# A state space branch beside attention: the doublings of two batches interleaved, instead of one batch after the other

## The chip, the cores and the metric

The kernel runs on the eight cores of one Trainium2 chip, one sequence of the batch on each. All cores run the same program and don't exchange data. The time is device time in microseconds of the slowest core. Engines: TensorE (PE), its weight loads (PEld), VectorE (DVE), ScalarE (ACT), GpSimd (POOL) and SyncE (SP), which here only issues DMAs.

## The reference

One layer: x of 4,096 x 1,024 is normalised and projected, and three branches follow: a state space branch (S5), an attention with latent projections (8 heads), and an attention over 256 memory rows. Their outputs are gated, projected, merged, normalised and added to x. What matters here is the state space branch, over 32 groups of 16 channels with 64 complex states, in both directions:

```python
def s5_direction(u_g, lam_re, lam_im, log_dt, b_re, b_im, c_re, c_im, reverse):
    ...
    bu_re = jnp.einsum('blgp,gnp->blgn', u_g, bb_re)
    bu_im = jnp.einsum('blgp,gnp->blgn', u_g, bb_im)
    ...
    _, _, s_re, s_im = lax.associative_scan(
        _complex_linear_combine, (a_re_t, a_im_t, bu_re, bu_im), reverse=reverse, axis=1)
    return jnp.einsum('blgn,gpn->blgp', s_re, c_re) - jnp.einsum('blgn,gpn->blgp', s_im, c_im)
```

The branch's output goes through d_skip * u + y, a gelu and a gated linear layer.

## The kernel before

Three stages, with a barrier between them. Stage a (to about 350 us) projects x and writes Q, K, V and u to DRAM. Stage n (to about 948 us) computes attention for the first three of eight strips of 512 queries, and beside it the whole state space branch but for its last layer. Stage m does the other strips beside the dense work.

**Attention in stage n.** There are 128 x 3 = 384 steps. In step n PE issues the scores of step n + 1 (two matmuls, L1409), then side work, then the values of step n - 1 (eight matmuls, L1423). ACT does one exponential of 128 x 1,024 in each step (L1375), from two pairs of PSUM banks in turn. After 16 steps (one head of one strip) ACT copies the sums (L1383), and DVE divides them (L1394, L1396).

**Side work and its clock.** s_groups (L795) is a list of groups of PE's side work, each with a length in units. A unit is the piece between two yields of s_pe. s_quota (L827) hands out 662 units evenly over the steps from 20 on, 662 / 362 = 1.83 a step. The other engines follow the same clock: `yield S_U[kind, b, n]` in s_dve, s_act and s_sp means that what follows is issued when the quota has reached the end of that group. Within each engine's queue the order is the written one.

**A batch** b of 16 is two groups of channels in two directions. In the order of its data:
- Tables: GB (parts 0 and 1) and CA (parts 2 and 3), each 128 x 1,024 or 1,056. `first` on DVE (L969) and `second` on POOL (L901; for every fourth table POOL does both products, L900) multiply in f32, `total` on DVE (L980) adds. tw2 has two buffers: `second(n)` waits for `total(n - 2)`.
- `g`: PE transposes GB into bank 7 (L1170), ACT copies it to GBT (L1091), twice.
- `f`, `k`: PE makes taps in bank 7 (L1194 to L1197), ACT copies them to Kev (L1099, L1102), SP spreads them into W with 16 DMAs.
- `e`, called ends: PE multiplies U (loaded by SP, three buffers) with GBT into bank 5 or 6, by the parity of b (L1212).
- `l`, levels 0 to 6, the doublings: DVE multiplies the bank with powers into e (L988, two buffers), PE adds shifted copies of e to the same bank (L1224, L1225).
- ACT copies the bank to Sb (L1109), `y` in two halves: PE multiplies W with U and CA with Sb into bank 7 (L1248 to L1256), DVE adds dcol * U and writes yv (L993). The second half waits for yv of the first.
- gelu: square on ACT (L1116), two products on POOL (gw, L947, L949), tanh on ACT (L1121), `doubled` on DVE (L1000), store on SP.

Within a batch's 38 units the groups stand in this order, b - 1 being the batch whose outputs are made and b + 1 the one whose tables are used:

```text
l0 g(b+1) l1 g(b+1) l2 y(b-1) l3 y(b-1) l4 f(b+1) l5 k(b+1) l6 e(b+1)
```

with 2 units for an l, 3 for g, f and k, 4 for y and e. Bank 7 is used by g, g, y, y, f, k in turn. POOL also issues the DMAs that convert weights (L908), some three per batch, ahead of the batch's products.

Of the kernel before, what the change touches and what calls it, by code (L numbers as in the profile page):

```python
# [834 lines left out]
def s_sp(k, t):  # L835
    sp = k.sp

    def inputs(b):

        if b >= 3:  # L840
            sp.wait_ge(k.v_y.s, 2 * (b - 2))
        for ji in range(8):
            k.d_U[b % 3].up(sp.dma_start(out=t.U[b % 3][ji * 16:(ji + 1) * 16], in_=k.ud[ji, b * 32:(b + 1) * 32].rearrange("(g c) j k -> c g (j k)", c=16)), 16)
# [24 lines left out]
    sp.wait_ge(k.d_y.s, k.d_y.n)  # L868

# [21 lines left out]
def s_pool(k, t):  # L891
    pool = k.pool

    def second(n):
# [4 lines left out]
        if n % 4 == 0:  # L899
            k.q_tw.up(pool.tensor_tensor(out=t.twp[:], in0=T1, in1=m1, op=ALU.mult))  # L900
# [24 lines left out]
    for b in range(NB + 1):  # L925
# [3 lines left out]
        if b == NB:  # L929
# [28 lines left out]
def s_dve(k, t):  # L958
# [12 lines left out]
    def total(n):  # L971
        b, part = divmod(n, 4)
# [42 lines left out]
    yield S_U["e", 0, 0]  # L1015
    for b in range(NB + 1):
# [64 lines left out]
def s_act(k, t):  # L1081
# [3 lines left out]
    def gt(b, hf):  # L1085
# [3 lines left out]
        if b >= 2:  # L1089
            a.wait_ge(k.p_h.s, 8 * (b - 2) + 1)  # L1090
# [34 lines left out]
    yield from taps(0, "f")  # L1125
    yield from taps(0, "k")
    for b in range(NB + 1):
        if b < NB:
            if b + 1 < NB:
                yield from gt(b + 1, 0)  # L1130
                yield from gt(b + 1, 1)
# [954 lines left out]
```

## Time and profile before

| | us |
|---|---|
| median of 3 runs (2322.81 to 2407.72) | 2323.61 |
| the profiled execution | 2341.31 |
| its span, slowest core (4) | 2339.0 |
| spans of the eight cores | 2295.5 to 2339.0 |

The profiled execution is 17.7 us longer than the median. The page gives busy times, shares of the span, and a chain of work that ended last; that chain is cut at the barrier behind stage n, so for stage n one reads the windows (busy time of each engine in a stretch), the waits (who waited for whom), the instructions of a line (minimum, median and maximum of their durations) and the timeline. A busy time includes time in which an instruction has started and is held up.

### The profile page before, as it was taken

Reading aid. Unit: us, or ns where it says so; the run is one execution under the profiler, and the core shown is the slowest. Engines: PE = TensorE matmul, PEld = TensorE weight load, DVE = VectorE, ACT = ScalarE, POOL = GpSimd, SP = SyncE. Lnnn points to the kernel's source line nnn. Section 1 sums busy time; section 2 is a strip of 40 time slices with the busy share of each in tenths; the row PEclk is TensorE's granted clock in tenths of the full one; section 3 lists DMA queues with packets and bytes.
Section 4 is the critical chain, followed back from the end, with each engine's and each line's share of the span. In section 5 each row is a group of like instructions: output and inputs, shape, how many; then the busy total and the mean of one; then the engine's idle time right before and its main releaser. Section 6 shows DMA issues by size and latency. Waiting matters only on the chain.

```text
span 2339.0 us, 53339 instructions; the slowest of 8 cores (2295.5 to 2339.0 us)
## 1 busy us (share of the span) xinstructions
PE 2057.1 (88%) x17768; PEld 1131.7 (48%) x17768; DVE 1094.9 (47%) x1746; ACT 1554.6 (66%) x2148; POOL 716.9 (31%) x590
## 2 busy tenths in 40 slices
PE   1788866787878788899999999999999999999997
PEld 0444433454555455455555555555555554444443
DVE  4677756888888772131231133123113313434343
ACT  2556527786788798787787787788777875323232
POOL 2666515565666541001201110120111012131313
PEclk9778778998999899999999999999999999999999
DMA  6497545656766573843453363355336334444433
GB/s 111 121 162 204 129 124 121 111 101 105 131 114 112 108 129 87 245 144 99 134 162 99 109 190 96 95 146 151 98 108 188 98 95 133 120 149 127 139 111 102
DMA packets 241716, 298.69 MB, mean 128 GB/s; under 512 B 129136, under 2 KB 169200, under 8 KB 234736
## 3 DMA queue, kind: packets, MB, share of 16 engines
q1 hardware_dynamic: 186224, 257.54, 40.9%
q0 software_dynamic: 55232, 37.75, 9.8%
q8 instruction: 155, 2.54, 0.5%
q14 instruction: 105, 0.86, 0.1%
HBM read 260.28 MB, written 64.82 MB: 139 GB/s over the span
## 4 chain that ended last, share of the span: by engine, by line
PE 52%; DMA 2%; DVE 2%; issue 1%; POOL 1%; SPq 1%; ACT 0%; DVEq 0%; POOLq 0%; ACTq 0%
PE psp L1865 22%; PE psp L1409 11%; PE psp L1905 7%; PE psp L1423 6%; PE psp L1914 4%; DMA att<-Qd 2%; PE psp L1871 1%; DVE actT L1698 1%; PE psp L1877 1%; DVE ygm L1696 1%; PE psp L1898 1%; POOL mergedT L1767 0%; DMA out<-ot 0%; SPq L1551 0%; DVE mtb L1713 0%
## 5 line engine op out<-in xcount | busy, mean ns | idle before, releaser
L1375 ACT ACTIVATE att<-psp 128x1024 bf16<-128x1024 f32 x1024 | 1040.3, 1026 | 313.1 <-PE psp L1409 302.6
L1865 PE MATMUL psp<-hTc,wr 128*128 128x512 bf16 x2560 | 663.1, 380 | 8.7 <-DVE actT L1693 4.7
L1409 PE MATMUL psp<-att 96*128 96x512 bf16 x2048 | 628.8, 388 | 40.2 <-DMA att<-Qd 19.8
L1423 PEld LDWEIGHTS psp<-att 128*128 128x128 bf16 x8192 | 384.3, 99 | 181.3 <-issue 28.7
L1423 PE MATMUL psp<-att 128*128 128x65 bf16 x8192 | 427.3, 196 | 5.1 <-ACT Oraw L1383 4.2
L1865 PEld LDWEIGHTS psp<-hTc,wr 128*128 128x128 bf16 x2560 | 247.4, 97 | 306.7 <-issue 14.3
L1762 POOL TENSOR_TENSOR mt<-mt,mtb 128x512 f32<-128x512 f32 x64 | 81.1, 1267 | 838.3 <-DVE mtb L1713 838.3
L1713 DVE SCALAR_TENSOR_TENSOR mtb<-th,psp 128x512 f32<-128x512 bf16 x128 | 88.0, 688 | 360.2 <-PE psp L1905 338.9
L1630 ACT ACTIVATE th<-psp,bgh 128x512 bf16<-128x512 f32 x192 | 131.4, 684 | 139.2 <-PE psp L1865 139.2
L1905 PE MATMUL psp<-actT,wbr 128*128 128x512 bf16 x768 | 210.4, 378 | 4.9 <-DVE actT L1698 4.9
L988 DVE TENSOR_TENSOR e<-psp,spw 128x1024 bf16<-128x1024 f32 x112 | 136.5, 1219 | 63.6 <-PE psp L1225 39.0
L1409 PEld LDWEIGHTS psp<-att 96*128 96x128 bf16 x2048 | 135.9, 100 | 51.6 <-issue 50.0
L1673 DVE SCALAR_TENSOR_TENSOR actT<-tz,psp 128x512 bf16<-128x512 bf16 x96 | 66.0, 687 | 175.3 <-ACT tz L1618 175.3
L1713 DVE SCALAR_TENSOR_TENSOR mt<-th,psp 128x512 f32<-128x512 bf16 x64 | 44.0, 688 | 181.7 <-PE psp L1905 180.1
L1914 PE MATMUL psp<-wo,mergedT 128*128 128x512 bf16 x512 | 123.5, 378 | 6.1 <-POOL mergedT L1767 6.1
L1767 POOL TENSOR_TENSOR mergedT<-mt,mtb 128x512 bf16<-128x512 f32 x64 | 82.1, 1282 | 150.9 <-DVE mtb L1713 150.1
L1905 PEld LDWEIGHTS psp<-actT,wbr 128*128 128x128 bf16 x768 | 74.3, 97 | 97.2 <-issue 6.3
L221 POOL TENSOR_SCALAR hb<-xt,sx 128x1024 bf16<-128x1024 f32 x24 | 68.2, 2844 | 104.8 <-DVE sx L403 104.8
L1722 DVE TENSOR_TENSOR ot<-psp,gpost 128x512 f32<-128x512 f32 x64 | 43.9, 691 | 107.5 <-ACT junko L1638 95.4
L901 POOL TENSOR_TENSOR tw<-Q,cimD 128x1056 f32<-128x1056 f32 x32 | 89.1, 2798 | 16.2 <-DVE GB L980 16.2
L901 POOL TENSOR_TENSOR tw<-P,bim 128x1024 f32<-128x1024 f32 x32 | 71.4, 2235 | 63.3 <-DVE CA L980 63.3
L1618 ACT ACTIVATE tz<-psp 128x512 bf16<-128x512 f32 x96 | 57.0, 594 | 40.9 <-PE psp L1865 40.7
(266 smaller groups left out, 2598.8 us busy)
## 6 DMA issues: line engine op xcount, KB each, us to landing
wr<-wsc SPq DMA_DIRECT2D x320, 256.0 KB, 2.8
att<-Vd SPq DMA_DIRECT2D x64, 520.0 KB, 6.0
att<-Kd SPq DMA_DIRECT2D x64, 512.0 KB, 5.3
xr<-x SPq DMA_DIRECT2D x32, 512.0 KB, 4.8
out<-ot POOLq DMA_DIRECT2D x32, 512.0 KB, 6.2
xt<-x SPq DMA_DIRECT2D x24, 512.0 KB, 6.2
wsc<-w_in POOLq DMA_DIRECT2D x40, 256.0 KB, 7.8
hTd<-att SPq DMA_DIRECT2D x8, 1024.0 KB, 5.2
```

Source lines behind the costliest of these rows:

```text
L901: k.q_tw.up(pool.tensor_tensor(out=t.tw2[n % 2][:, :, 0:E], in0=T2, in1=m2, op=ALU.mult))
L988: k.v_e.up(tt(out=t.e[(7 * b + l) % 2][:], in0=X, in1=pw, op=ALU.mult))
L1375: k.a_exp.up(k.act.activation(out=k.ta.PT[n % 3], in_=k.PSP[n % 2][:, :], func=AF.Exp, scale=QSCALE))
L1409: inst = pe.matmul(k.PS[2 * (n % 2) + i], lhsT=t.KT[qi % 2][0:96, kt * 128:(kt + 1) * 128], rhs=t.QT[qi % 2][0:96, :], start=True, stop=True)
L1423: inst = pe.matmul(k.PS[4][:, j * 65:(j + 1) * 65], lhsT=t.PT[n % 3][:, i * 512 + j * 128:i * 512 + (j + 1) * 128], rhs=t.VA[qi % 2][:, 2 ...
L1630: k.a_gate.up(a.activation(out=t.th[x % 3][:], in_=pb(kd, n), func=AF.Tanh, bias=t.bgh[:, b * 8 + m:b * 8 + m + 1], scale=0.5))
L1713: k.v_gate.up(stt(out=dst[:], in0=t.th[x % 3][:], scalar=1.0, in1=pb(kd, n), op0=ALU.add, op1=ALU.mult))
L1762: k.q_add.up(pool.tensor_tensor(out=t.mt[m % 2][:], in0=t.mt[m % 2][:], in1=t.mt2[0][:], op=ALU.add))
L1767: k.q_add.up(pool.tensor_tensor(out=t.mergedT[:, m, :], in0=t.mt[m % 2][:], in1=t.mt2[1][:], op=ALU.add))
L1865: inst = pe.matmul(out, lhsT=t.wr[w % W_RING][:, kk, :], rhs=hT[:, kk, :], start=(kk == 0), stop=(kk == 7))
L1905: inst = pe.matmul(out, lhsT=t.wbr[:, b, kk, m * 128:(m + 1) * 128], rhs=t.actT[:, b, kk, :], start=(kk == 0), stop=(kk == 3))
L1914: inst = pe.matmul(out, lhsT=t.mergedT[:, kk, ti * 128:(ti + 1) * 128], rhs=t.wo[:, kk, hf * 512:(hf + 1) * 512], start=(kk == 0), stop=(k ...
```

## The change

The levels of two batches alternate. In iteration p of s_groups stand, for batch p, ends, levels 0 to 2 and its taps; for batch p - 1, levels 3 to 6; for batch p - 2, the outputs; for batch p + 1, the transposes:

```text
l3(p-1) e(p) g(p+1) l0(p) g(p+1) l4(p-1) y(p-2) l1(p) y(p-2) l5(p-1) f(p) l2(p) l6(p-1) k(p)
```

The loops of DVE, ACT and POOL follow, with 18 iterations for 17. Tables are made in another order (T_ORDER): GB of batch p + 2 and CA of batch p + 1 in iteration p; the fourth table that POOL multiplies alone is now a CA. U has four buffers. The semaphore p_h becomes two, one for each parity of the batch, and e takes its buffer by the place of the level in the list (S_L). Taps come one batch later than before against the transposes, outputs one batch later against ends. The semaphore v_mh is merged into v_BB, and d_wb in stage m reuses d_hTs.

```diff
-    g = [("g", 0, 0, 3), ("g", 0, 1, 3), ("f", 0, 0, 3), ("k", 0, 0, 3), ("e", 0, 0, 4)]
-    for b in range(NB):
-        nxt, prv = b + 1 < NB, b >= 1
-        for lv in range(7):
-            g += [("l", b, lv, 2)]
-            if lv < 2 and nxt:
-                g += [("g", b + 1, lv, 3)]
-            if lv in (2, 3) and prv:
-                g += [("y", b - 1, lv - 2, 4)]
-            if lv == 4 and nxt:
-                g += [("f", b + 1, 0, 3)]
-            if lv == 5 and nxt:
-                g += [("k", b + 1, 0, 3)]
-            if lv == 6 and nxt:
-                g += [("e", b + 1, 0, 4)]
+    g = [("g", 0, 0, 3), ("g", 0, 1, 3)]
+    for p in range(NB + 1):
+        a, b, nxt, prv = p < NB, p >= 1, p + 1 < NB, p >= 2
+        if b:
+            g += [("l", p - 1, 3, 2)]
+        if a:
+            g += [("e", p, 0, 4)]
+        if nxt:
+            g += [("g", p + 1, 0, 3)]
+        if a:
+            g += [("l", p, 0, 2)]
+        if nxt:
+            g += [("g", p + 1, 1, 3)]
+        if b:
+            g += [("l", p - 1, 4, 2)]
+        if prv:
+            g += [("y", p - 2, 0, 4)]
+        if a:
+            g += [("l", p, 1, 2)]
+        if prv:
+            g += [("y", p - 2, 1, 4)]
+        if b:
+            g += [("l", p - 1, 5, 2)]
+        if a:
+            g += [("f", p, 0, 3), ("l", p, 2, 2)]
+        if b:
+            g += [("l", p - 1, 6, 2)]
+        if a:
+            g += [("k", p, 0, 3)]
...
+S_L = {(b, n): i for i, (b, n) in enumerate((b, n) for kd, b, n, u in S_GROUPS if kd == "l")}
...
-    for b in range(3):
+    for b in range(4):
         inputs(b)
...
-    ev += [(S_U["y", b - 3, 1] + 6, 2, b) for b in range(3, NB)]
+    ev += [(S_U["y", b - 4, 1] + 6, 2, b) for b in range(4, NB)]
...
+T_ORDER = [(b, d) for b in range(2) for d in range(2)]
+for _b in range(NB):
+    T_ORDER += [(_b, 2), (_b, 3)]
+    if _b + 2 < NB:
+        T_ORDER += [(_b + 2, 0), (_b + 2, 1)]
+T_N = {x: n for n, x in enumerate(T_ORDER)}
...
-    b, part = divmod(n, 4)
+    b, part = T_ORDER[n]
...
-        v.wait_ge(k.p_h.s, 8 * b + l + 1)
+        v.wait_ge(k.p_h[b % 2].s, 8 * (b // 2) + l + 1)
...
-    yield S_U["e", 0, 0]
-    for b in range(NB + 1):
-        if b < NB:
-            nxt, more, prv = b + 1 < NB, b + 2 < NB, b >= 1
-            level(b, 0)
-            if nxt:
-                first(4 * b + 6)
-            yield S_U["l", b, 0]
-            level(b, 1)
-            if nxt:
-                total(4 * b + 6)
-            yield S_U["l", b, 1]
-            level(b, 2)
-            if nxt:
-                first(4 * b + 7)
-            yield S_U["l", b, 2]
-            level(b, 3)
-            if b >= 2:
-                doubled(b - 2)
-            if nxt:
-                total(4 * b + 7)
-            if prv:
-                yield S_U["y", b - 1, 0]
-                y(b - 1, 0)
-            yield S_U["l", b, 3]
-            level(b, 4)
-            if more:
-                first(4 * b + 8)
-            if prv:
-                yield S_U["y", b - 1, 1]
-                y(b - 1, 1)
-            yield S_U["l", b, 4]
-            level(b, 5)
-            if more:
-                total(4 * b + 8)
-            yield S_U["l", b, 5]
-            level(b, 6)
-            if more:
-                first(4 * b + 9)
-                total(4 * b + 9)
-            if nxt:
-                yield S_U["e", b + 1, 0]
-        else:
-            for gi in range(2):
-                yield S_U["y", b - 1, gi]
-                if gi == 0:
-                    doubled(b - 2)
-                y(b - 1, gi)
+    for p in range(NB + 2):
+        a, o, nxt, more, prv = p < NB, 1 <= p <= NB, p + 1 < NB, p + 2 < NB, p >= 2
+        if a:
+            yield S_U["e", p, 0]
+            level(p, 0)
+        if o:
+            yield S_U["l", p - 1, 3]
+            level(p - 1, 4)
+        if more:
+            first(4 * p + 6)
+            total(4 * p + 6)
+        if a:
+            yield S_U["l", p, 0]
+            level(p, 1)
+        if more:
+            first(4 * p + 7)
+        if o:
+            yield S_U["l", p - 1, 4]
+            level(p - 1, 5)
+        if more:
+            total(4 * p + 7)
+        if p >= 3:
+            doubled(p - 3)
+        if prv:
+            yield S_U["y", p - 2, 0]
+            y(p - 2, 0)
+        if a:
+            yield S_U["l", p, 1]
+            level(p, 2)
+        if more:
+            first(4 * p + 8)
+        if prv:
+            yield S_U["y", p - 2, 1]
+            y(p - 2, 1)
+        if o:
+            yield S_U["l", p - 1, 5]
+            level(p - 1, 6)
+        if more:
+            total(4 * p + 8)
+        if a:
+            yield S_U["l", p, 2]
+            level(p, 3)
+        if more:
+            first(4 * p + 9)
+            total(4 * p + 9)
+        elif nxt:
+
+            for n in (4 * p + 6, 4 * p + 7):
+                first(n)
+                total(n)
...
+    for p in range(NB + 2):
+        if p < NB + 1:
+            if p + 1 < NB:
+                yield from gt(p + 1, 0)
+                yield from gt(p + 1, 1)
+            if p >= 2:
+                yield from square(p - 2)
+            if p < NB:
+                yield from taps(p, "f")
+            if p >= 1:
+                yield from states(p - 1)
+            if p < NB:
+                yield from taps(p, "k")
+            if p >= 2:
+                yield from gelu(p - 2)
...
-            pe.wait_ge(k.v_tab.s, tabs(4 * b + 1))
-            if b:
-                pe.wait_ge(k.a_kv.s, 2 * b)
+            pe.wait_ge(k.v_tab.s, tabs(T_N[b, 1]))
+            if b >= 2:
+                pe.wait_ge(k.a_kv.s, 2 * (b - 1))
+            elif b == 1:
+                pe.wait_ge(k.a_gt.s, 2)
...
-            if b + 2 < NB:
-                pe.wait_ge(k.a_gt.s, 2 * (b + 2) + 2)
+            if b + 3 < NB:
+                pe.wait_ge(k.a_gt.s, 2 * (b + 3) + 2)
...
-    t.U = [sbt(k, es, "U%d" % i, [128, 2, 512], BF16) for i in range(3)]
+    t.U = [sbt(k, es, "U%d" % i, [128, 2, 512], BF16) for i in range(4)]
```

## Rows read from the trace of the kernel before

**Rows 1.** The page: busy us, share of the span and instructions of each engine.
```profile
PE 2057.1 (88%) x17768; PEld 1131.7 (48%) x17768; DVE 1094.9 (47%) x1746; ACT 1554.6 (66%) x2148; POOL 716.9 (31%) x590
```

**Rows 2.** The windows of stage n: first a row of columns, then two stretches.
```profile
core 4: us, PE busy (x) PEld busy (x) DVE busy (x) ACT busy (x) POOL busy (x), PEclk, DMA share, GB/s
...
453.50:843.00 389.50, 311.86 (x3650) 200.17 (x3650) 330.66 (x237) 306.70 (x350) 241.53 (x126) 0.92 0.62 114
399.00:887.00 488.00, 392.22 (x4646) 252.63 (x4647) 401.70 (x297) 389.01 (x442) 283.78 (x149) 0.93 0.63 114
```

**Rows 3.** The waits of PE, 399 to 887 us: total, times, longest, in us.
```profile
PE psp L1224 <- DVE e L988: 50.5, 30, 5.5
PE psp L1248 <- DVE yv L993: 14.8, 8, 4.2
...
PE psp L1170 <- ACT GBT L1091: 6.2, 8, 1.1
PE psp L1197 <- ACT Kev L1099: 5.5, 4, 1.8
PE psp L1248 <- ACT GBT L1091: 5.2, 7, 1.2
```

**Rows 4.** The waits of ACT and of DVE in the same stretch.
```profile
ACT att L1375 <- PE psp L1409: 95.0, 99, 5.9
...
DVE e L988 <- PE psp L1225: 37.6, 55, 2.3
```

**Rows 5.** The windows from one level 0 on DVE to the next, single batches.
```profile
425.50:453.50 28.00, 23.62 (x302) 15.37 (x298) 23.76 (x19) 25.27 (x30) 16.40 (x10) 1.00 0.60 107
453.50:490.60 37.10, 27.90 (x306) 17.87 (x306) 31.73 (x22) 27.15 (x32) 23.03 (x13) 0.86 0.70 128
...
744.70:782.10 37.40, 28.19 (x306) 17.98 (x306) 29.91 (x20) 26.45 (x32) 21.94 (x11) 0.86 0.46 78
...
815.00:843.00 28.00, 25.73 (x304) 17.16 (x304) 22.25 (x20) 22.86 (x27) 16.03 (x9) 0.90 0.60 109
843.00:870.20 27.20, 23.93 (x307) 15.86 (x306) 17.74 (x18) 25.33 (x29) 14.71 (x10) 1.00 0.91 129
```

**Rows 6.** Instructions of lines: ns minimum/median/maximum, first and last start in us.
```profile
L988 DVE TENSOR_TENSOR e<-psp,spw x112: 1208/1224/1226, 399.0 to 887.2; 128x1024 bf16<-128x1024 f32 x112
...
L993 DVE SCALAR_TENSOR_TENSOR yv<-U,dcol,psp x32: 733/747/748, 438.8 to 908.1; 128x512 f32<-128x512 bf16 x32
...
L969 DVE TENSOR_TENSOR tw<-Q,creD x32: 1241/1997/6203, 365.3 to 850.3; 128x1056 f32<-128x1056 f32 x32
...
L980 DVE TENSOR_TENSOR CA<-tw x32: 1241/1248/2446, 366.7 to 854.2; 128x1056 bf16<-128x1056 f32 x32
...
L901 POOL TENSOR_TENSOR tw<-P,bim x32: 2013/2026/3052, 352.8 to 829.1; 128x1024 f32<-128x1024 f32 x32
L901 POOL TENSOR_TENSOR tw<-Q,cimD x32: 2079/3068/3127, 358.0 to 845.0; 128x1056 f32<-128x1056 f32 x32
...
L947 POOL TENSOR_TENSOR gw<-gw,yv x16: 2340/2344/2813, 446.8 to 912.5; 128x1024 f32<-128x1024 f32 x16
...
L949 POOL TENSOR_TENSOR gw<-gw,yv x16: 2346/3148/3386, 449.3 to 915.0; 128x1024 f32<-128x1024 f32 x16
...
L1396 DVE TENSOR_TENSOR att<-Oraw,rinv x64: 424/426/6206, 381.9 to 1957.6; 128x256 bf16<-128x256 f32 x64
```

**Rows 7.** The timeline of DVE, then of POOL: start us, us, instruction.
```profile
744.66 1.21 DVE L988 TENSOR_TENSOR e<-psp,spw 128x1024 bf16<-128x1024 f32 x1
745.79 2.01 DVE L969 TENSOR_TENSOR tw<-Q,creD 128x1056 f32<-128x1056 f32 x1
...
751.92 5.49 DVE L969 TENSOR_TENSOR tw<-Q,creD 128x1056 f32<-128x1056 f32 x1
...
752.01 2.30 POOL L900 TENSOR_TENSOR twp<-P,bre 128x1024 f32<-128x1024 f32 x1
754.01 2.28 POOL L901 TENSOR_TENSOR tw<-P,bim 128x1024 f32<-128x1024 f32 x1
```

More of the change, by code:

```diff
@@ L838, in inputs @@
     def inputs(b):
-        if b >= 3:
-            sp.wait_ge(k.v_y.s, 2 * (b - 2))
+        if b >= 4:
+            sp.wait_ge(k.v_y.s, 2 * (b - 3))
         for ji in range(8):
-            k.d_U[b % 3].up(sp.dma_start(out=t.U[b % 3][ji * 16:(ji + 1) * 16], in_=k.ud[ji, b * 32:(b + 1) * 32].rearrange("(g c) j k -> c g (j k)", c=16)), 16)
+            k.d_U[b % 4].up(sp.dma_start(out=t.U[b % 4][ji * 16:(ji + 1) * 16], in_=k.ud[ji, b * 32:(b + 1) * 32].rearrange("(g c) j k -> c g (j k)", c=16)), 16)
     def taps(b):
@@ L899, in second @@
         if n % 4 == 0:
-            k.q_tw.up(pool.tensor_tensor(out=t.twp[:], in0=T1, in1=m1, op=ALU.mult))
+            k.q_tw.up(pool.tensor_tensor(out=t.twp[:, :, 0:E], in0=T1, in1=m1, op=ALU.mult))
         k.q_tw.up(pool.tensor_tensor(out=t.tw2[n % 2][:, :, 0:E], in0=T2, in1=m2, op=ALU.mult))
@@ L924, in s_pool @@
         second(n)
-    for b in range(NB + 1):
+    for b in range(NB + 2):
         for n in range(len(tiles) * b // 15, min(len(tiles) * (b + 1) // 15, len(tiles))):
@@ L940, in s_pool @@
         if b == NB - 2:
-            pool.wait_ge(k.v_tab.s, tabs(4 * (NB - 1) + 1))
+            pool.wait_ge(k.v_tab.s, tabs(T_N[NB - 1, 1]))
             for i in range(2):
                 k.d_wkv.up(pool.dma_start(out=t.wkv[i], in_=k.mem_w_kv.rearrange("(k p) c -> p k c", p=128)[:, 4 * i:4 * i + 4]), 16)
-        if b >= 1:
-            pool.wait_ge(k.a_sq2.s, b)
-            k.q_gw.up(pool.tensor_tensor(out=t.gw[:], in0=t.gw[:], in1=t.yv[(b - 1) % 2][:], op=ALU.mult))
+        if b >= 2:
+            pool.wait_ge(k.a_sq2.s, b - 1)
+            k.q_gw.up(pool.tensor_tensor(out=t.gw[:], in0=t.gw[:], in1=t.yv[b % 2][:], op=ALU.mult))
             pool.wait_ge(k.q_gw.s, k.q_gw.n)
-            k.q_gw.up(pool.tensor_tensor(out=t.gw[:], in0=t.gw[:], in1=t.yv[(b - 1) % 2][:], op=ALU.add))
+            k.q_gw.up(pool.tensor_tensor(out=t.gw[:], in0=t.gw[:], in1=t.yv[b % 2][:], op=ALU.add))
         if more:
@@ L971, in total @@
     def total(n):
-        b, part = divmod(n, 4)
+        b, part = T_ORDER[n]
         E, T1, T2, m1, m2, dst = s_tables(k, t, n)
@@ L987, in level @@
         pw = k.spw[:, :, l, 2 * b:2 * b + 2, :].rearrange("p r g d -> p r (g d)").unsqueeze(3).to_broadcast(sh)
-        k.v_e.up(tt(out=t.e[(7 * b + l) % 2][:], in0=X, in1=pw, op=ALU.mult))
+        k.v_e.up(tt(out=t.e[S_L[b, l] % 2][:], in0=X, in1=pw, op=ALU.mult))
     def y(b, gi):
@@ L992, in y @@
         v.wait_ge(k.p_y.s, g + 1)
-        k.v_y.up(stt(out=t.yv[b % 2][:, gi * 512:(gi + 1) * 512], in0=t.U[b % 3][:, gi, :], scalar=k.dcol[:, g:g + 1], in1=PS[7], op0=ALU.mult, op1=ALU.add))
+        k.v_y.up(stt(out=t.yv[b % 2][:, gi * 512:(gi + 1) * 512], in0=t.U[b % 4][:, gi, :], scalar=k.dcol[:, g:g + 1], in1=PS[7], op0=ALU.mult, op1=ALU.add))
     def doubled(b):
@@ L1124, in s_act @@
     yield from gt(0, 1)
[L1125 to L1131, printed above, removed]
-            if b >= 1:
-                yield from square(b - 1)
-            if b + 1 < NB:
-                yield from taps(b + 1, "f")
-            if b + 1 < NB:
-                yield from taps(b + 1, "k")
-            yield from states(b)
-            if b >= 1:
-                yield from gelu(b - 1)
+    for p in range(NB + 2):
[13 more added lines that the diff above has]
+                yield from gelu(p - 2)
         else:
             a.wait_ge(k.d_mem.s, 16)
-            a.wait_ge(k.v_tab.s, tabs(4 * (NB - 1) + 1))
+            a.wait_ge(k.v_tab.s, tabs(T_N[NB - 1, 1]))
             for i in range(2):
@@ L1151, in s_act @@
                 k.a_memn.up(a.activation(out=t.memn[:, i, :], in_=t.memt[:, i, :], func=AF.Copy, scale=t.rs2[:, i:i + 1]))
-            yield from square(b - 1)
-            yield from gelu(b - 1)
+            yield from square(NB - 1)
+            yield from gelu(NB - 1)
 def s_pe(k, t):
@@ L1211, in ends @@
             for jt in range(4):
-                inst = pe.matmul(PS[5 + b % 2][:, q * 128:(q + 1) * 128], lhsT=t.GBT[b % 2][:, gi, d, jt, :], rhs=t.U[b % 3][:, gi, jt * 128:(jt + 1) * 128], start=(q == 0 and jt == 0), stop=(jt == 3), skip_group_check=True)
+                inst = pe.matmul(PS[5 + b % 2][:, q * 128:(q + 1) * 128], lhsT=t.GBT[b % 2][:, gi, d, jt, :], rhs=t.U[b % 4][:, gi, jt * 128:(jt + 1) * 128], start=(q == 0 and jt == 0), stop=(jt == 3), skip_group_check=True)
             if q == 3:
-                k.p_h.up(inst)
+                k.p_h[b % 2].up(inst)
             yield
@@ L1218, in level @@
         s = 1 << l
-        n = 7 * b + l
+        n = S_L[b, l]
         pe.wait_ge(k.v_e.s, n + 1)
@@ L1319, in s_alloc @@
     k.d_y = Sig(nc, "d_y")
-    k.d_U = [Sig(nc, "d_U%d" % i) for i in range(3)]
+    k.d_U = [Sig(nc, "d_U%d" % i) for i in range(4)]
+    k.p_h = [Sig(nc, "p_h%d" % i) for i in range(2)]
     t = K()
-    t.U = [sbt(k, es, "U%d" % i, [128, 2, 512], BF16) for i in range(3)]
+    t.U = [sbt(k, es, "U%d" % i, [128, 2, 512], BF16) for i in range(4)]
     t.jm_b = sbt(k, es, "jm_b", [128, 128], BF16)
@@ L1327, in s_alloc @@
     t.tw1 = sbt(k, es, "tw1", [128, 2, 33, 16], F32)
-    t.twp = sbt(k, es, "twp", [128, 2, 32, 16], F32)
+    t.twp = sbt(k, es, "twp", [128, 2, 33, 16], F32)
     t.tw2 = [sbt(k, es, "tw2%d" % i, [128, 2, 33, 16], F32) for i in range(2)]
@@ L1957, in stage_m @@
     k.d_out = [Sig(nc, "d_out%d" % i) for i in range(3)]
-    k.d_wb = [Sig(nc, "d_wb%d" % i) for i in range(3)]
+    k.d_wb = [Sig(nc, "d_wb%d" % i, k.d_hTs[i]) for i in range(3)]
     for n in ("d_hT", "d_ys", "d_xr"):
```

32 lines of the change are left out of this document (16 added, 16 removed).

## The prediction

> **What bounds the kernel now.** The page comes first [rows 1]. TensorE (PE) is busy for 88% of the span, so a change pays only where PE idles. The windows then cut the span [rows 2]. The doublings fill 399 to 887 us. PE is busy for 392 of those 488 us, ACT for 389, DVE for 402. No engine is full, so the time goes into their waiting for each other. The waits of PE tell for what [rows 3]: 50.5 us for the products e of VectorE (DVE), 14.8 us for the copy yv out of bank 7, some 17 us for copies of ScalarE (GBT, Kev). ACT loses 95.0 us waiting for scores, while DVE waits 37.6 us for the doublings' matmuls [rows 4]: PE and DVE hand one batch back and forth, and the exponentials stop meanwhile.
>
> The windows from one first level to the next give single batches [rows 5]. Long ones take 37 us (453.5 and 744.7), short ones 28.0 and 27.2. Twelve batches lie in 453.5 to 843.0, 32.46 us each, with 27.6 us of DVE busy in each (330.7 / 12) [rows 2]. The short last one (843.0) builds no GB tables; ACT is busy for 25.3 of its 27.2 us. I take 27.2 us as the pace of attention and side work without a long stop.
>
> DVE is inflated in the long batches. By the minima [rows 6] a batch needs 7 x 1.22 (e) + 2 x 0.74 (yv) + 3 x 1.24 (tw) + 4 x 1.24 (GB, CA) + 1.2 (yg, as an e) + about 0.6 (1.3 attention outputs at 0.42) = 20.5 us. The missing 7 us are in the operations with SBUF inputs alone: tw has a median of 2.0 and a maximum of 6.2 us, L1396 goes from 0.42 to 6.2, while e never leaves 1.21 to 1.23. The timeline shows the partner: the tw of 751.92 lasts 5.49 us while twp and tw run on GpSimd (POOL) [rows 7].
>
> The Trainium skill (SBUF — State Buffer, "SBUF: two separate sides") calls the shared DVE and GpSimd port pair an exclusive lock, which a DVE operation with two SBUF inputs and a GpSimd operation hold in turn, each for its whole instruction. The rows just named agree: the blocked ones are those, and e, with one input in PSUM, is never blocked.
>
> **The change, part by part.** The number of operations of the steady batch stays: 38 units, seven levels, four tables, the same DMAs. The units sum to 662 as before (16 batches of 38 and 54 of idle and memory units), so the quota per attention step is the same, 1.83 units. Only distances change.
>
> (a) The level chain. Before, level 0 follows ends with no unit between, the others with 2 to 4 units (1.4 to 2.9 us at 27.2 / 38 = 0.716 us a unit). In that gap DVE has to finish a table operation and do the 1.22 us e. After, a batch's levels lie 3 (ends to 0), 9, 9, 5, 12, 10 and 5 units apart. Tightest is ends to level 0 with 2.1 us, against 1.22 + 0.3 us. I take the 50.5 us of waits for e down to 5 us. The bounds are 0 and 20 us, the latter if DVE comes late from its last tables to half of the first levels (15 x 1.4).
>
> (b) Bank 7. It stays a single bank with the order g, g, y, y, f, k and 2 units between g, g, y, y and f, now 4 between f and k. The second half of y still waits for yv of the first, 2 units behind it. DVE has more to do before that yv: from the end of ends it does e0, e4, first, total, e1, first, e5, total, doubled, yv. Spacings in the timeline are 1.13 us for an e and 1.24 for a tw [rows 6, 7]: 4 x 1.13 + 2 x 1.24 + 2 x 1.24 + 0.24 (total waits for its own first) + 1.13 + 0.75 + 0.3 (first wait) = 11.9 us without any blocking. Attention outputs fall into it 0.55 times, 0.3 us. Blocking: 7 us in 9.3 exposed operations is 0.75 us for each, so 4.2 us for the 5.55 here, if it stays as before. Placed by hand, with twp starting behind total and tw behind it, only two operations are caught, 0.8 us each, 1.6 us. I take the middle, 2.9 us. So yv ends 15.1 us behind ends. PE gets from there to the second y in 16 units, 11.5 us. It waits 3.6 us in every batch; between 2.3 (1.6 us of blocking) and 4.9 us (4.2).
>
> (c) The rest of the batch. From yv to the next ends there are 22 units, 15.8 us, for three e, one yv and three table operations (8 us, 12 with blocking). DVE catches up, so the wait in (b) doesn't grow from batch to batch.
>
> (d) POOL: 2.01 + 2 x 2.01 + 2 x 2.08 + 2.34 + 2.35 = 14.9 us of its own per batch [rows 6]; twp moves from a GB to a CA table, 1,056 elements for 1,024, +0.07 us. Its partner for gw, square, is still issued 3 units behind y and gelu 16 behind; 5.5 us of gw fit into 13 units (9.3 us). No cost.
>
> (e) SP: the fourth U buffer puts 8 more DMA issues ahead of the first step, behind the loads of the first strips, where PE isn't waiting for them; later loads are as many. Taps and stores keep their events and their waits, with a whole batch before W is read. What is behind them on SP, the next K, Q and V, is asked for a strip ahead. Nothing. If a load did come late, its price would be some microseconds in the step that opens a strip, 24 of them.
>
> (f) The ends. At the start, tables for two batches are made before attention's side work begins; nothing. At the end, levels 3 and 4, and 5 and 6, of batch 15 stand back to back: two waits of 1.5 us. The gelu of batch 14 comes 16 units behind its y, and yv of batch 15 only 14 behind it, with doubled ahead of it on DVE: about 1.5 us more. Against that, batches 14 and 15 lose their wait at level 0, 1 to 2 us each. Together 0 to +3, I take +1.
>
> **The sum.** A middle batch becomes 27.2 + 3.6 (yv) = 30.8 us, with the residual 0.3 us for e (5 / 15) inside the rounding of the pace, whose own batch holds such waits. Twelve take 369.6 us against 389.5: -19.9. The batch before them (28.0 us) [rows 5] is near the pace already, and the first only fills the pipeline: 0. The ends +1. Fewer long stops also keep the clock up: 0.92 in the middle against 1.00 in the short batch [rows 2, 5]. That pace is at full clock, and the new waits are shorter than the 5.5 us ones but more even; I take nothing for it, at most 0.5 us a batch, 6 us, either way. Sum -19 to -25; I say -22 us. The profiled execution took 2341.3 us (span 2339.0) and becomes 2319; the median, 17.7 us below it, goes from 2323.6 to about 2301.
>
> **The rivals.**
>
> *All hidden.* The blocking falls on slack and yv is in time: every batch takes the pace. 12 x (32.46 - 27.2) = -63 us, with half a microsecond left over -57: 2261 to 2267. For it: the batch at 815.0 took 28.0 us at a clock of 0.90 and with tables. Against it: the chain in (b) is longer than 11.5 us even without blocking. By the minima the operations that exclude each other sum to 14.9 + 3 x 1.24 + 4 x 1.24 + 1.2 + 0.6 = 25.4 us a batch, 93% of 27.2, so two queues that block each other can hardly be packed so well. Should they in truth fill a batch with one handover gap of 0.24 us at each of 16 operations, it would be 29.2 us: 12 x 3.3 = -39 us, 2284.
> That they add up at all is the rule of the Trainium skill named above (an exclusive lock, not shared bandwidth); without it nothing forbids 27.2.
>
> *The wait changes its name.* PE loses for yv what it lost for e: no change, 2315 to 2330. This needs a wait of 5.3 us a batch (32.46 - 27.2), 1.7 us over my term, near the upper bound 4.9.
>
> *Slower: a double block ahead of yv.* Where POOL comes late, twp and tw are queued together and one DVE operation waits out both: 5.49 us instead of 1.24 [rows 7], 4.25 us more. In the kernel before this hit some batches, and part of it fell into other waits. If it now hit every batch between ends and yv, PE would wait 3.6 + 4.25 = 7.9 us, a batch 35.1 us: 2.6 x 12 = +32, 2355. It decides above 5.3 us. Against it: placed by hand, POOL ends its last tw and the weight loads some 4 us behind ends, while total, which releases twp, ends 5 us behind: twp then waits for total, and not the other way round. The margin is one us.
>
> **How the numbers follow.** My forecast (2284 to 2312, the 39 us case included) has 0.5. All hidden: 0.17. The wait changes its name: 0.2. Slower: 0.13. Both edges cost a little on either side: the range goes from 2264 (half of the first rival inside) to 2336, and leaves 2 in 10 out. The limit of 2%, about what a measurement of this kernel can tell from no change, is 46 us: below 2277 only the first rival and the lower edge of mine, 0.2. Above 2370 only a worse form of the slower one, 0.04. Within 2%: 0.76.
>
> **What would show it.** Right: PE's waits for e between 399 and 887 fall from 50.5 to under 20 us; those for yv rise from 14.8 to 30 to 60 us and stand at the second half of y; a middle batch takes 30 to 31 us; e stays 1.22 us, and DVE's busy time stays near 27 us a batch. Wrong: yv waits under 15 us with batches below 29 us (the blocking fell on slack); a DVE table operation of over 5 us in most batches (slower); waits at the GBT and Kev copies growing past their 17 us (bank 7 bound by ACT, which I left out); a changed time outside of 350 to 948 us, where the change does nothing that counts.

## The result and the profile after

| | before | after |
|---|---|---|
| median, us | 2323.2 (4 runs) | 2293.8 (4 runs) |
| ratio, 95% interval | | 0.9885, 0.9854 to 0.9915 |
| profiled execution: span of the slowest core | 2339.0 | 2289.9 |
| stage n, median of the eight cores | 592.2 | 565.1 |
| a middle batch, mean of the eight cores | 32.27 | 30.26 |

The kernel became 29.5 us shorter (1.3%); 22 had been forecast. That is clear of noise and inside the 2% that count as the same. In one of the four runs of each kernel a die ran at a lower clock; ratios and intervals leave such runs out, and without them the medians here are 2322.8 and 2292.2 us. A middle batch is the distance on DVE from level 0 of batch 2 to level 0 of batch 14, divided by 12.

The page of the changed kernel, the parts that changed:

```profile
span 2289.9 us, 53096 instructions; the slowest of 8 cores (2260.4 to 2289.9 us)
...
PE 1991.8 (87%) x17526; PEld 1115.6 (49%) x17768; DVE 1072.5 (47%) x1746; ACT 1549.4 (68%) x2148; POOL 725.1 (32%) x590
```

On this core 242 of the 17,768 matmul records are missing, so its PE busy time on the page is too low and isn't compared with the one before. The profiled executions differ by 49 us, more than the medians. So the stages have to be told apart. Stage n is taken from the first score to the first dense matmul, two rows of the view by line (ns minimum/median/maximum, first and last start in us), here for the slowest core:

```profile
L1439 PE MATMUL psp<-att x2048: 376/378/634, 339.8 to 1906.5; 96*128 96x512 bf16 x187
...
L1895 PE MATMUL psp<-hTc,wr x2428: 376/379/634, 906.2 to 2259.7; 128*128 128x512 bf16 x187
```

906.2 - 339.8 = 566.4 us on this core. Over the eight cores the stage took 586.0 to 594.8 us before and 559.0 to 567.2 after: the two groups don't touch. Its medians differ by 27.1 us, nearly the whole 29.5 us of the times. What lies outside (the first stage 8 us, the last 6 us less) moved as much between executions of kernels with the same code there, as the later runs showed: their last stage took 1374 to 1382 us.

The windows of the changed kernel: the columns, then twelve middle batches, all levels, and two single batches:

```profile
core 2: us, PE busy (x) PEld busy (x) DVE busy (x) ACT busy (x) POOL busy (x), PEclk, DMA share, GB/s
416.50:781.10 364.60, 299.25 (x3611) 197.07 (x3624) 307.67 (x234) 301.13 (x347) 247.67 (x124) 0.95 0.66 117
374.00:841.00 467.00, 384.69 (x4668) 252.85 (x4684) 386.25 (x297) 388.03 (x447) 290.81 (x148) 0.96 0.66 119
534.10:562.20 28.10, 23.96 (x309) 15.97 (x307) 24.37 (x20) 25.12 (x30) 20.81 (x11) 1.00 0.63 115
562.20:598.20 36.00, 28.24 (x331) 18.13 (x329) 29.30 (x22) 27.92 (x33) 23.30 (x14) 0.91 0.72 129
```

Twelve batches take 364.6 us where it was 389.5 [rows 2], 30.4 on this core; PE's clock there is 0.95 for 0.92. DVE's busy time is 25.6 us a batch (307.7 / 12) where it was 27.6. There are still batches of 28 and of 36 us, where they were 28 and 37 [rows 5]. Now the waits of PE over the levels, and those of ACT and DVE (total, times, longest):

```profile
PE psp L1277 <- DVE yv L1019: 32.4, 13, 4.3
...
PE psp L1253 <- DVE e L1014: 11.3, 9, 2.7
PE psp L1277 <- ACT GBT L1119: 9.2, 13, 1.3
...
PE psp L1199 <- ACT GBT L1119: 4.0, 6, 1.1
...
PE psp L1226 <- ACT Kev L1127: 0.5, 1, 0.5
```

```profile
ACT att L1405 <- PE psp L1439: 77.1, 69, 6.0
...
DVE e L1014 <- PE psp L1254: 22.3, 32, 2.6
```

The products e held PE for 50.5 us [rows 3], now for 11.3. The copy yv held it for 14.8, now for 32.4, and 40.4 in the whole stage, 14 times: once in each of the twelve middle batches, 1.4 to 4.3 us, 31.5 in all, once for 1.0 us, and once for 8.0 us in the last batch. The waits at the copies of ScalarE went from 17 to 14 us. ACT still loses 77 of its 95 us [rows 4]. The operations of DVE:

```profile
L1014 DVE TENSOR_TENSOR e<-psp,spw x112: 1206/1216/1226, 373.9 to 841.3; 128x1024 bf16<-128x1024 f32 x112
...
L995 DVE TENSOR_TENSOR tw<-P,bre x31: 1207/1659/4825, 339.5 to 759.8; 128x1024 f32<-128x1024 f32 x31
L995 DVE TENSOR_TENSOR tw<-Q,creD x17: 1258/2143/3248, 358.9 to 806.9; 128x1056 f32<-128x1056 f32 x17
```

e is as constant as before, tw still reaches 4.8 us [rows 6]. The timeline of the batch at 562.2 shows what PE now waits for, first DVE, then POOL, then the matmul of PE that had waited:

```profile
562.17 2.35 DVE L1014 TENSOR_TENSOR e<-psp,spw 128x1024 bf16<-128x1024 f32 x2 [1.02 <-PE psp L1241]
564.45 1.66 DVE L995 TENSOR_TENSOR tw<-P,bre 128x1024 f32<-128x1024 f32 x1
566.35 1.23 DVE L1006 TENSOR_TENSOR GB<-tw 128x1024 bf16<-128x1024 f32 x1 [0.24 <-DVE tw L995]
567.49 1.22 DVE L1014 TENSOR_TENSOR e<-psp,spw 128x1024 bf16<-128x1024 f32 x1
568.62 4.83 DVE L995 TENSOR_TENSOR tw<-P,bre 128x1024 f32<-128x1024 f32 x1
573.37 0.17 DVE L1424 RECIPROCAL rinv<-Oraw 128x4 f32<-128x4 f32 x1
573.64 0.42 DVE L1426 TENSOR_TENSOR att<-Oraw,rinv 128x256 bf16<-128x256 f32 x1
573.99 1.22 DVE L1014 TENSOR_TENSOR e<-psp,spw 128x1024 bf16<-128x1024 f32 x1
575.12 1.22 DVE L1006 TENSOR_TENSOR GB<-tw 128x1024 bf16<-128x1024 f32 x1
576.25 1.22 DVE L1026 SCALAR_TENSOR_TENSOR yg<-gw,yv 128x1024 bf16<-128x1024 f32 x1
577.39 0.74 DVE L1019 SCALAR_TENSOR_TENSOR yv<-U,dcol,psp 128x512 f32<-128x512 bf16 x1
...
566.45 1.76 POOL L934 DMA_DIRECT2D wsc<-w_in  x2
567.99 2.33 POOL L926 TENSOR_TENSOR twp<-Q,creD 128x1056 f32<-128x1056 f32 x1
570.03 2.33 POOL L927 TENSOR_TENSOR tw<-Q,cimD 128x1056 f32<-128x1056 f32 x1
...
578.27 1.22 PE L1277 MATMUL psp<-U,W 128*128 128x512 bf16 x3 [4.27 <-DVE yv L1019]
```

From the first e behind ends to the end of yv DVE works without a pause for 16.0 us (562.17 to 578.13): four e, two tables in four operations, an attention output, doubled, yv. One tw takes 4.83 us, while POOL's twp and tw run in one piece behind its DMA issues. PE has reached the second half of y 4.27 us earlier.

The long wait in the last batch has another cause:

```profile
857.29 1.22 DVE L1026 SCALAR_TENSOR_TENSOR yg<-gw,yv 128x1024 bf16<-128x1024 f32 x1 [14.76 <-DMA yd<-yg]
858.43 0.74 DVE L1019 SCALAR_TENSOR_TENSOR yv<-U,dcol,psp 128x512 f32<-128x512 bf16 x1
...
859.69 0.53 PE L1277 MATMUL psp<-U,W 128*128 128x384 bf16 x1 [7.98 <-DVE yv L1019]
```

On DVE `doubled` of batch 14 stands ahead of the first yv of batch 15, and it starts only when the store of the batch before has landed (DMA yd<-yg); the tanh that it needs had ended at 853.15.

### The profile page after: what moved, and what is told of

Same layout as the page of the kernel before. It is cut to its first block, busy times and chain, and to the rows that moved or that the text cites. A ratio compares the mean times of both kernels' runs of the same rounds, so it can differ in the third digit from the quotient of the medians.

```text
span 2289.9 us, 53096 instructions; the slowest of 8 cores (2260.4 to 2289.9 us)
## 1 busy us (share of the span) xinstructions
PE 1991.8 (87%) x17526; PEld 1115.6 (49%) x17768; DVE 1072.5 (47%) x1746; ACT 1549.4 (68%) x2148; POOL 725.1 (32%) x590
## 4 chain that ended last, share of the span: by engine, by line
PE 52%; DMA 2%; issue 2%; DVE 2%; POOL 1%; SPq 1%; ACT 0%; another core or an unknown queue 0%; DVEq 0%; ACTq 0%; POOLq 0%
PE psp L1895 23%; PE psp L1439 11%; PE psp L1935 7%; PE psp L1453 6%; PE psp L1944 3%; DMA att<-Qd 1%; DMA out<-ot 1%; PE psp L1901 1%; PE psp L1928 1%; PE psp L1907 1%; DVE actT L1728 1%; DVE ygm L1726 1%; POOL mergedT L1797 0%; DVE mtb L1743 0%
## 5 line engine op out<-in xcount | busy, mean ns | idle before, releaser
L1895 PE MATMUL psp<-hTc,wr 128*128 128x512 bf16 x2428 | 634.4, 380 | 15.6 <-DVE actT L1723 4.7
L1935 PE MATMUL psp<-actT,wbr 128*128 128x512 bf16 x733 | 201.7, 378 | 6.9 <-DVE actT L1728 4.9
L927 POOL TENSOR_TENSOR tw<-Q,cimD 128x1056 f32<-128x1056 f32 x32 | 87.7, 2743 | 29.8 <-DVE GB L1006 29.8
L927 POOL TENSOR_TENSOR tw<-P,bim 128x1024 f32<-128x1024 f32 x32 | 78.6, 2468 | 15.8 <-DVE CA L1006 13.3
```

Source lines behind the costliest of these rows:

```text
L927: k.q_tw.up(pool.tensor_tensor(out=t.tw2[n % 2][:, :, 0:E], in0=T2, in1=m2, op=ALU.mult))
L1895: inst = pe.matmul(out, lhsT=t.wr[w % W_RING][:, kk, :], rhs=hT[:, kk, :], start=(kk == 0), stop=(kk == 7))
L1935: inst = pe.matmul(out, lhsT=t.wbr[:, b, kk, m * 128:(m + 1) * 128], rhs=t.actT[:, b, kk, :], start=(kk == 0), stop=(kk == 3))
```

## Experiments

All are read by stage n of one profiled execution each, the median of the eight cores; its spread over them is 4 to 9 us, and 3 us between two kernels isn't read as a difference. A middle batch is measured as above. Ratios with an interval are given where a kernel was timed in rounds.

| kernel | stage n, us | middle batch, us | PE waits for e, us | PE waits for yv, us |
|---|---|---|---|---|
| before | 592.2 | 32.3 | 51 | 17 |
| changed | 565.1 | 30.3 | 12 | 40 |
| changed, yv first | 532.0 | 27.6 | 11 | 12 |
| changed, doubled behind yv | 546.8 | 28.9 | 12 | 29 |
| changed, one more product ahead of yv | 578.2 | 31.3 | 12 | 46 |
| changed, one more product behind yv | 567.3 | 30.3 | 11 | 42 |
| changed, tables of POOL cut | 515.7 | 26.6 | 4 | 12 |
| before, tables of POOL cut | 537.6 | 28.0 | 25 | 3 |
| before, ends earlier | 597.0 | 32.7 | 61 | 15 |
| before, yv first | 577.6 | 31.1 | 54 | 3 |
| changed, weight DMAs behind | 562.1 | 30.0 | 12 | 36 |
| before, weight DMAs behind | 569.1 | 30.4 | 39 | 11 |
| changed, yv first and weight DMAs behind | 526.8 | 27.0 | 10 | 9 |
| before, four U | 594.1 | 32.4 | 51 | 17 |

The waits are those of one core (the slowest) in stage n. In the changed kernel, with one product more or the weight DMAs behind too, 8 to 9 us of the waits for yv are the one in the last batch, with the tables of POOL cut 9.9 of the 12 us; it is gone where doubled or both operations stand behind yv.

**Is it DVE's chain ahead of yv?** Three runs take one or two operations out of the chain ahead of yv or put one in, and a fourth puts one behind it. In the first, yv comes first:

```diff
+        if prv:
+            yield S_U["y", p - 2, 0]
+            y(p - 2, 0)
         if more:
             total(4 * p + 7)
         if p >= 3:
             doubled(p - 3)
-        if prv:
-            yield S_U["y", p - 2, 0]
-            y(p - 2, 0)
```

> The changed kernel with the first yv of a batch moved ahead of total and doubled in DVE's order. Theory (PE waits for yv because of DVE's chain behind ends): the chain loses total and doubled, 1.24 + 1.13 us and the blocking of two exposed operations, 2.4 to 4 us; PE's waits for yv fall from 40 us to under 15, stage n (first score to first dense matmul, median of the cores) from 565 to 540 to 552 us. Rival (the waits for yv lie beside ScalarE's pace and cost nothing): waits fall, the stage stays within 3 us of 565.

The waits of PE in it:

```profile
PE psp L1253 <- DVE e L1014: 11.4, 9, 2.7
PE psp L1277 <- DVE yv L1019: 7.8, 6, 2.4
PE psp L1223 <- DVE yv L1019: 4.7, 5, 1.8
```

Stage n is 532.0 us, 33 less than with the change alone and more than was expected. The median of four runs is 2264.9 us, the ratio to the kernel before 0.973 (0.9695 to 0.9765). The waits for yv fall to 12.5 us, 28 less, of which 8 are the wait in the last batch. A middle batch is 2.7 us shorter. The rival (they cost nothing) is out.

The second moves doubled alone:

```diff
+        if prv:
+            yield S_U["y", p - 2, 0]
+            y(p - 2, 0)
         if p >= 3:
             doubled(p - 3)
-        if prv:
-            yield S_U["y", p - 2, 0]
-            y(p - 2, 0)
```

> Only doubled (1.13 us on DVE) is moved behind the first yv. Theory: waits for yv fall by about 1.1 us in each of the 14 batches that have one, 40 to some 25 us, stage n by 10 to 15 us. Rival (they cost nothing): stage n stays within 3 us of 565.

546.8 us: 18.3 less, for 15 operations of 1.2 us moved, and more than the 10 to 15 expected. The waits for yv fall by 12 us, but 8 of them are again the one in the last batch; in the middle batches they fall by some 4 us where the batches shorten by 16 (12 x 1.35). So the waits alone don't price the move. The third adds one in the same place (the result is not used):

```diff
+        if l == 5:
+            tt(out=t.spare[:], in0=X, in1=pw, op=ALU.mult)
         k.v_e.up(tt(out=t.e[S_L[b, l] % 2][:], in0=X, in1=pw, op=ALU.mult))
```

> One more DVE product of level 5 (1.13 us, an input in PSUM, its result is not used) ahead of the first yv in each batch. Theory: waits for yv grow by 12 to 18 us, stage n from 565 to 575 to 583. Rival (DVE has slack there, what counts is the pace of ScalarE): under 3 us more.

578.2 us: 13.1 more, as expected, but the waits for yv grow by 6 us only, not by 12 to 18. A part of the rest is in PE's busy time. The windows of stage n on core 3, where no matmul record is missing, for the kernel before, the changed one, this one, and the one with yv first (columns as above: the stretch, its length, PE busy, and last but two the granted clock):

```profile
335.90:928.00 592.10, 475.84 (x5556) 301.75 (x5557) 437.43 (x334) 478.74 (x540) 316.23 (x164) 0.92 0.59 115
```

```profile
336.20:901.20 565.00, 465.51 (x5556) 300.11 (x5557) 421.26 (x334) 474.14 (x540) 322.44 (x164) 0.95 0.62 119
```

```profile
349.50:929.10 579.60, 471.15 (x5556) 304.01 (x5557) 433.35 (x350) 473.97 (x540) 322.51 (x164) 0.93 0.61 116
```

```profile
328.60:858.70 530.10, 454.31 (x5556) 294.20 (x5557) 416.61 (x334) 474.54 (x540) 324.55 (x164) 0.96 0.67 128
```

Before to changed, PE is idle 116 and then 99 us, and busy 476 and then 466 us, with the same 5,556 matmuls: 17 us come from stops and 10 from busy time, at a clock of 0.95 for 0.92. With one more product it is 9 us of idle and 6 of busy time more, on this core, at 0.93. With yv first 76 us idle and 454 busy at 0.96. So a stop of PE costs more than it lasts: the stage changed by 1.5 to 1.6 times what PE's idle time did, and by 1.9 times with doubled moved (18 us for 10 of idle time, medians of the cores without missing records). The fourth run puts the product of the same length elsewhere, ahead of the e of level 2:

```diff
+        if l == 2:
+            tt(out=t.spare[:], in0=X, in1=pw, op=ALU.mult)
```

> The changed kernel with one more DVE product per batch of 1.13 us, as in the run that put it ahead of the first yv (stage n 565 to 578), but now behind it, ahead of the product of level 2. Theory (DVE has slack between the two yv): stage n stays within 3 us of 565. Rival (DVE's total time counts, wherever it stands): 575 or more.

567.3 us, 2 more. The same operation costs 13 us ahead of yv and nothing that can be told behind it. DVE's total time doesn't bound the stage, its place in the queue does.

**What does the blocking by GpSimd cost?** Its table products are cut to 2 of 32 or 33 columns from the third batch on, in the changed kernel and in the one before, so the tables are incomplete:

```diff
+        X = E if n < 8 else 2
-        k.q_tw.up(pool.tensor_tensor(out=t.tw2[n % 2][:, :, 0:E], in0=T2, in1=m2, op=ALU.mult))
+        k.q_tw.up(pool.tensor_tensor(out=t.tw2[n % 2][:, :, 0:X], in0=T2[:, :, 0:X], in1=m2[:, :, 0:X], op=ALU.mult))
```

and likewise for twp.

> GpSimd's table products are cut to 2 of 32 or 33 columns from the third batch on, so the tables are wrong, but GpSimd hardly blocks DVE. Theory (blocking makes DVE late): DVE's tw and totals fall to 1.2 us, waits for yv from 40 to under 12 us, a middle batch to 27 to 28 us, stage n to 535 to 550. Rival (the chain is too long by itself, 11.9 us against 11.5): waits for yv stay above 20 us.

> The kernel before with GpSimd's table products cut to 2 columns from the third batch on (its tables are wrong). Theory (blocking by GpSimd makes the long batches, and the level chain has its own price, which the change removes): stage n falls from 592 to 550 to 565 us, PE's waits for e from 51 to 20 to 35 us. It stays 30 us or more above the changed kernel with the same cut (516). Rival (all that PE waits for comes from blocking, the order of the levels is worth nothing): stage n falls to 516 to 525.

The waits of PE, changed kernel first, and its tw on DVE:

```profile
PE psp L1279 <- DVE yv L1021: 12.2, 7, 9.9
PE psp L1255 <- DVE e L1016: 4.5, 4, 2.7
```

```profile
L997 DVE TENSOR_TENSOR tw<-P,bre x31: 1207/1215/1226, 335.3 to 707.4; 128x1024 f32<-128x1024 f32 x31
```

```profile
PE psp L1226 <- DVE e L990: 25.2, 22, 1.9
PE psp L1250 <- DVE yv L995: 3.3, 3, 2.6
```

The changed kernel falls by 49.4 us to 515.7, the one before by 54.6 to 537.6, both further than the range that was given. In the trace of the kernel before and in that of the changed one DVE doesn't wait for a product of GpSimd over the levels (its waits there are for PE, but for some of up to 0.6 us for itself and ScalarE), so the cut takes away blocking, not the lateness of tables. In the kernel before, the stage comes out between theory and rival: blocking is the larger part of what PE waits for, and it makes the level chain late. The rest is the chain's own: 21.9 us still separate the two orders without blocking, 27.1 with it. The expected distance of 30 us was too much. The middle batch of the changed kernel, 26.6 us, is the pace of attention and side work when DVE is in time.

**Is the distance at level 0 the point?** One part alone, in the kernel before, with the two semaphores p_h that it needs:

```diff
             if lv == 5 and nxt:
-                g += [("k", b + 1, 0, 3)]
-            if lv == 6 and nxt:
-                g += [("e", b + 1, 0, 4)]
+                g += [("e", b + 1, 0, 4), ("k", b + 1, 0, 3)]
```

> The kernel before with one part of the change: ends of the next batch stands ahead of its second taps and of level 6, so 5 units lie between ends and level 0, with the two semaphores p_h; nothing else is staggered. Theory (each level chain has too little distance, level 0 is one of seven): the waits at level 0, some 1.5 us in each batch, go away, stage n from 592 to 575 to 587 us. Rival (level 0 is where nearly all comes from): stage n comes to 570 or less.

```profile
PE psp L1222 <- DVE e L986: 60.6, 27, 5.1
```

597.0 us, 5 more than before, and the waits for e grow to 61 us. Both expectations fail. By the timeline the waits at level 0 are still there, 14 of them for 29.8 us on one core, against 16 for 26.7 before: ends comes earlier on PE, but the e of level 0 stands on DVE where it stood, behind that of level 6 and two table operations. This trace also has 7 DVE operations of over 4 us where the kernel before had 6. By the gain of 23.1 us for six of them, below, one is worth some 4 us (an estimate), so nearly all of the 5 us; a gain isn't hidden behind it. This distance in PE's list is worth nothing while DVE's queue stays as it is; the change had moved both.

**Is DVE's order enough without interleaving?** The kernel before, with the first yv ahead of doubled and total in its loop:

```diff
+            if prv:
+                yield S_U["y", b - 1, 0]
+                y(b - 1, 0)
             if b >= 2:
                 doubled(b - 2)
             if nxt:
                 total(4 * b + 7)
-            if prv:
-                yield S_U["y", b - 1, 0]
-                y(b - 1, 0)
```

> The kernel before with only DVE's order changed: the first yv ahead of doubled and total. Theory (before, the level chain is what PE waits for, yv is 17 of 68 us): waits for yv fall from 17 to under 6 us, but some of it comes back as waits for e; stage n from 592 to 577 to 588. It doesn't reach the changed kernel with the same move (532). Rival (DVE's order alone, without interleaving, gives the gain): 550 or less.

```profile
PE psp L1224 <- DVE e L988: 53.9, 31, 5.5
PE psp L1248 <- DVE yv L993: 2.6, 1, 2.6
```

577.6 us. The waits for yv are gone, those for e a little up, 14.6 us gained. The same move is worth 33 us in the changed kernel. Seen the other way, interleaving is worth 27.1 us with the old place of yv and 45.6 us with yv first (577.6 to 532.0).

**Why does one DVE operation take 5 to 6 us?** Every DVE operation of over 4 us in the traces above (6 before, 4 after, on the slowest core) stands where POOL's twp and tw follow on its DMA issues without a wait. The DMA issues are moved:

```diff
-        for n in range(len(tiles) * b // 15, min(len(tiles) * (b + 1) // 15, len(tiles))):
-            weights(n)
         ...
         if more:
             second(4 * b + 8)
             second(4 * b + 9)
+        for n in range(len(tiles) * b // 15, min(len(tiles) * (b + 1) // 15, len(tiles))):
+            weights(n)
```

> The changed kernel with GpSimd's weight DMAs moved from ahead of twp and tw to behind the two table products. All DVE operations of over 4 us in the traces so far lie where twp and tw follow on DMA issues without a wait. Theory (that adjacency makes one DVE operation wait out both): no table operation of DVE over 4 us is left, four batches gain 2 to 3 us, stage n from 565 to 553 to 560. Rival (a DVE operation that comes during twp loses to tw anyway): as many operations over 4 us as now, stage n within 3 us of 565.

> The kernel before with the weight DMAs of GpSimd behind its two table products. Its six DVE operations of over 4 us all lie where the products follow on the DMA issues. Theory (each of them stops the level chain, which has no slack): none is left, the batches of 35 to 37 us go to 32, stage n from 592 to 570 to 583, more than the 3 us that the same move gave behind the change. Rival (as there): 589.

The durations of tw, changed kernel, then in the kernel before those of tw and of L1396, and PE's waits there:

```profile
L995 DVE TENSOR_TENSOR tw<-P,bre x31: 1207/1675/2267, 336.3 to 752.3; 128x1024 f32<-128x1024 f32 x31
L995 DVE TENSOR_TENSOR tw<-Q,creD x17: 1259/2141/3523, 355.8 to 800.9; 128x1056 f32<-128x1056 f32 x17
```

```profile
L969 DVE TENSOR_TENSOR tw<-Q,creD x32: 1241/1978/3166, 346.3 to 808.7; 128x1056 f32<-128x1056 f32 x32
...
L1396 DVE TENSOR_TENSOR att<-Oraw,rinv x64: 424/426/2319, 362.8 to 1921.5; 128x256 bf16<-128x256 f32 x64
```

```profile
PE psp L1224 <- DVE e L988: 39.4, 26, 4.9
PE psp L1248 <- DVE yv L993: 10.6, 6, 3.2
```

The maxima fall from 4.8 to 3.5 and from 6.2 to 3.2 us: the double block is gone in both. So it goes with the adjacency; how the hardware brings it about, these runs don't show. The Trainium skill (SBUF — State Buffer, "SBUF: two separate sides") lets the operation that starts first hold the shared port pair for its whole instruction. The single blocks agree with it: the longest, 3.5 us, is the tw's own 1.26 us and no more than one GpSimd product of 2.3 us. The double ones go beyond it: the tw of 568.62 had begun before POOL's second product (570.03) and still waited for its end. The gain is 23.1 us in the kernel before, one more than the 9 to 22 expected, and 3.0 in the changed one, which can't be told from nothing, where 5 to 12 were expected: its waits for yv only fall from 40 to 36 us. The single blocks are left, with a median tw of 1.68 us; that they keep the chain late is likely and was not tried alone.

The two moves in the kernel that isn't interleaved, yv first and the weight DMAs behind, were not tried together. If their gains added up, 14.6 and 23.1 us, they would give 554 us (an estimate), less than the 565.1 of the interleaving alone.

Both moves together:

> The changed kernel with both moves: the first yv ahead of total and doubled, the weight DMAs behind the two table products. Theory: on top of the first move (stage n 532 us) another 2 to 8 us, as the waits for yv are already 12 us: 524 to 530; the time 2255 to 2264 us. Rival (the rest is no longer DVE's): 532 stays within 3 us.

The window of twelve batches in it:

```profile
422.20:746.20 324.00, 286.00 (x3622) 189.06 (x3623) 297.79 (x234) 300.58 (x346) 253.60 (x124) 0.99 0.75 134
```

Stage n is 526.8 us, 5 less than with yv first alone, and a batch takes 27.0 us on this core at a clock of 0.99, near the 26.6 without blocking. The ratio to the kernel before is 0.9751 (0.973 to 0.9772), against 0.973 (0.9695 to 0.9765) for yv first alone: in the whole time the 5 us can't be told. Both are faster than the changed kernel.

**Four buffers for U alone**, in the kernel before, with the semaphores merged (the edit is that of the change in s_sp and s_alloc):

> The kernel before with only the four buffers for U and the merged semaphores. Theory: nothing, stage n within 3 us of 592. Rival (loads of U were late, or the eight more DMA issues at the start push the others back): over 3 us either way.

594.1 us, 2 more, and the waits are those of before. Nothing.

## Why the prediction was right, and where its terms were off

The forecast was 2301 us in 2264 to 2336; 2293.8 was measured. The steps:

- *What bounds the kernel: the waits between DVE and PE, not a full engine.* Right. The waits for e fell to 12 us (under 20 forecast), those for yv rose to 40 (30 to 60) and stand at the second half of y, and e stayed 1.22 us. The same operation of DVE cost 13 us in one place and 2 in the other.
- *The pace of 27.2 us.* Right to 0.6 us: 26.6 without GpSimd's products, 27.0 with both moves.
- *(b), the wait for yv, 3.6 us in every batch.* Every middle batch has one, but the term was too large: 31.5 us in twelve, 2.6 each, inside the 2.3 to 4.9 that were given. The middle batch took 30.3 us where 30.8 had been said. On the slowest core the four middle batches with a tw of over 4 us wait 2.9 to 4.3 us, the others 1.4 to 2.9. So 24.1 us came from the twelve batches (12 x 2.01), where 19.9 had been worked out.
- *(f), the ends of the stage, +1.* Wrong in sign: 27.1 - 24.1 leaves a gain of 3.0 us outside the twelve batches. Its piece at the tail, 1.5 us for doubled ahead of yv, was an 8.0 us wait, as doubled waited for a store and not for the gelu. Little of that counted: with doubled behind yv the wait is gone, and what lies outside the twelve batches falls by 2 us only. Where the 3 us were gained wasn't tried.
- *The sum.* The terms give -19.9 + 1 = -18.9 us; -22 was said, and no term stands for the other 3 us. That -22 lies nearer to the measured -29.5 than the terms do is luck.
- *The clock, nothing.* A miss that the sum hid: between the two kernels PE's busy time fell by 10 us and its idle time by 17. The pace was read from a batch at full clock, so a part of this was in the sum without being named.
- *DVE's busy time stays near 27 us.* It fell to 25.6.
- *(e), U, and the other DMAs, nothing.* Right for U by its own run; the wait for a store at the tail, above, was left out. *(d), POOL, nothing,* was not tried alone.
- *The level chain, part (a): distance removes the waits.* The outcome is right, the reason was told too simply. Ends moved alone on PE gained nothing (597.0), and the change moved DVE's order with it.
- *The double block ahead of yv* was the rival on the other side, held off by a margin of one microsecond. It did occur, in four batches of every core. With it gone the stage gains no more than 3 us, so it was no threat here; before the change it cost 23 us.
- *The wait changes its name* was half true: of some 39 us of waits for e that went, some 23 came back at yv.
- *All hidden* (2261 to 2267) didn't occur. The kernel with yv first comes to that time, 2264.9 us, by a shorter chain and not by slack in this one.

## What to carry to other kernels

When two chains are interleaved on one engine, rewrite the in-order queue of the engine that answers too; one group moved on PE alone gained nothing here. Then look for the next point at which it must be in time (here the copy out of a single bank) and put nothing ahead of it that may come later. That second step, one copy moved ahead of two operations, gave 33 us of stage n behind the interleaving's 27. In the kernel that wasn't interleaved it gives only 15, and the interleaving then 46: the two are worth more together (60 us) than apart (42), so neither has a price of its own. An operation's price is that of its place: 1.13 us a batch was 13 us, or 2, which is nothing that can be told, and a small instruction ought not to be judged by its engine's total.

## What hadn't been expected of the hardware

A stop of PE costs more than it lasts: one more product of 1.13 us a batch lengthened PE's idle time by 9 us and its busy time by 6 us on one core, at a granted clock of 0.93 for 0.95 over the stage. A DVE operation with both inputs in SBUF takes 1.2 us alone (0.4 for the smaller one of L1396) and up to 6.2 us where two GpSimd products follow directly on GpSimd's DMA issues; with the DMA issues elsewhere it is at most 3.5 us.
